# Moving one scratch tensor behind the gated product in on-chip memory: a hybrid convolution and attention layer on 8 cores

## What was changed

One allocation moves.

The line that allocates `halo32` goes from ahead of `h` to behind the tensors that lie over `g_hi` and `g_lo`.

```diff
         x_halo = x_gains[:, KD + KD * TC:].rearrange("p (k t) -> p k t", k=KD)
-        halo32 = sb("halo32", [P, KD, HX])
         h = sb("h", [P, KD, T])
         u_hi = sb("u_hi", [P, KD, TX], F32R)
         u_lo = sb("u_lo", [P, KD, TX], F32R)
...
         assert over[0] <= g_at + 4 * FT * OWN and over[1] <= g_at + 8 * FT * OWN
+        halo32 = sb("halo32", [P, KD, HX])
         k32, halo_q = sb("k32", [P, TX]), sb("halo_q", [P, QT, HALO_ROWS])
```

## The computation

```python
def reference(x, ...):
    u = rms_norm(x, norm_mix_g)
    gate_b, gate_c, hc, q, k, v = split(u @ w_in)          # 1024 -> 2304
    y_conv = gate_b * causal_dwconv(gate_c * hc, conv_w)   # short convolution, width 3
    q, k = rms_norm(q, q_norm_g), rms_norm(k, k_norm_g)    # per head of 64
    y_attn = sliding_window_attention(q, k, v, sinks, bias, d)   # window 128
    y = concatenate([rms_norm(y_conv, ...), rms_norm(y_attn, ...)])
    h = x + y @ w_out
    u = rms_norm(h, norm_ffn_g)
    up = causal_dwconv(u @ w_up, ffn_conv_w) + ffn_conv_b  # 1024 -> 2 * 2816
    g, val = up[..., :D_FF], up[..., D_FF:]
    return h + (silu(g) * val) @ w_down                    # 2816 -> 1024
```

## Baseline

| what | value |
|---|---|
| time, median of 3 runs | 306.88 us (306.81 to 307.19) |
| the profiled execution: its own time | 307.39 us |
| the profiled execution: span of the slowest core (core 5) | 305.4 us |
| spans of the 8 cores | 303.7 to 305.4 us |
| TensorE matmul busy | 300.4 us (98%) |
| VectorE busy | 238.7 us (78%) |
| ScalarE busy | 178.8 us (59%) |
| GpSimd busy | 67.3 us (22%) |
| granted TensorE clock | 1.0 on all cores (0.999 on core 4) |

### One profiled run, no edit

The page is one execution under the profiler, slowest core; times in us unless marked ns, Lnnn a source line. Parts: engine busy times, 40 slices in busy tenths (PEclk is TensorE's granted clock), DMA queues, the critical chain, the costliest instruction groups (busy, mean ns, idle before and its releaser), DMA issues.

```text
span 305.4 us, 5986 instructions; the slowest of 8 cores (303.7 to 305.4 us)
## 1 busy us (share of the span) xinstructions
PE 300.4 (98%) x2387; PEld 291.0 (95%) x2387; DVE 238.7 (78%) x439; ACT 178.8 (59%) x318; POOL 67.3 (22%) x48
## 2 busy tenths in 40 slices
PE   8999999999999999999999999999999999999996
PEld 6998888889999999999999999999999999999996
DVE  2697978798979885999999999999999965555510
ACT  4777876684657666766656656657667453333310
POOL 1000000000000001676466466466452000000000
PEclk9999999999999999999999999999999999999999
DMA  7988955226632853656646545555556569777300
GB/s 160 303 264 210 170 186 188 79 69 201 179 126 106 246 181 120 190 181 202 195 152 206 179 166 200 181 175 186 178 179 151 176 188 282 199 208 198 94 19 17
DMA packets 17271, 52.61 MB, mean 172 GB/s; under 512 B 1843, under 2 KB 4188, under 8 KB 17244
## 3 DMA queue, kind: packets, MB, share of 16 engines
q1 hardware_dynamic: 17200, 52.18, 57.0%
q10 hardware_dynamic: 44, 0.05, 0.1%
HBM read 51.16 MB, written 1.06 MB: 171 GB/s over the span
## 4 chain that ended last, share of the span: by engine, by line
PE 85%; DMA 7%; DVE 4%; SPq 2%; ACT 1%; issue 1%
PE psum L535 27%; PE psum L537 27%; PE psum L536 27%; DMA w_raw<-w_main 7%; PE psum L675 1%; DVE w_lo L428 1%; PE psum L652 1%; PE psum L631 1%; SPq L488 1%; PE psum L554 1%; SPq L484 1%; DVE w_lo L983 0%; DVE u_lo L1027 0%; DVE scratch L1033 0%; DVE scratch L1038 0%
## 5 line engine op out<-in xcount | busy, mean ns | idle before, releaser
L535 PE MATMUL psum<-u_hi,w_hi 128*128 128x258 f32 (+2 forms) x496 | 144.5, 291 | 0.3 <-DVE w_lo L428 0.2
L536 PE MATMUL psum<-u_lo,w_hi 128*128 128x258 f32 (+2 forms) x496 | 141.4, 285 | 0.0
L537 PE MATMUL psum<-u_hi,w_lo 128*128 128x258 f32 (+2 forms) x496 | 141.3, 285 | 0.0
L771 ACT ACTIVATE w_hi<-w_raw 128x1024 fp32r<-128x1024 f32 (+1 forms) x91 | 94.0, 1034 | 38.5 <-PE psum L537 32.8
L428 POOL TENSOR_TENSOR w_lo<-w_raw,w_hi 128x512 fp32r<-128x512 f32 x40 | 66.1, 1671 | 163.4 <-ACT w_hi L771 163.4
L428 DVE TENSOR_TENSOR w_lo<-w_raw,w_hi 128x1024 fp32r<-128x1024 f32 (+1 forms) x71 | 84.2, 1190 | 21.9 <-ACT w_hi L771 21.9
L535 PEld LDWEIGHTS psum<-u_hi,w_hi 128*128 128x128 f32 x496 | 94.0, 189 | 2.9 <-issue 1.4
L536 PEld LDWEIGHTS psum<-u_lo,w_hi 128*128 128x128 f32 x496 | 94.0, 190 | 0.3
L537 PEld LDWEIGHTS psum<-u_hi,w_lo 128*128 128x128 f32 x496 | 94.1, 190 | 0.0
L535 PE MATMUL psum<-g_hi,w_hi 128*128 128x256 f32 (+1 forms) x240 | 67.8, 283 | 0.0
L537 PE MATMUL psum<-g_hi,w_lo 128*128 128x256 f32 (+1 forms) x240 | 67.5, 281 | 0.0
(11 more groups left out here) (124 smaller groups left out, 206.5 us busy)
## 6 DMA issues: line engine op xcount, KB each, us to landing
w_raw<-w_main SPq DMA_DIRECT2D x67, 512.0 KB, 3.7
w_raw<-w_down SPq DMA_DIRECT2D x16, 448.0 KB, 4.3
w_raw<-w_down SPq DMA_DIRECT2D x8, 512.0 KB, 4.4
w_raw<-w_main SPq DMA_DIRECT2D x6, 256.0 KB, 7.0
bias<-bias_rows SPq DMA_DIRECT2D x2, 512.0 KB, 8.3
out<-h SPq DMA_DIRECT2D x8, 128.0 KB, 4.0
x_gains<-x SPq DMA_DIRECT2D x3, 260.0 KB, 7.0
x_gains<-x SPq DMA_DIRECT2D x1, 504.0 KB, 9.4
```

The costliest lines, as they stand in the source:

```text
L535: pe.matmul(o, hi, a_hi, start=first, stop=False)
L536: pe.matmul(o, hi, a_lo, start=False, stop=False)
L537: return pe.matmul(o, lo, a_hi, start=False, stop=last)
L771: act.activation(w_hi[:, u % SLOTS, 0:n], w_raw[:, u % RAW_SLOTS, 0:n], ACT.Copy).then_inc(w_hi_done, 1)
```

## A guess before measuring

The prediction took TensorE, full in the up- and down-projection, to bound the kernel. With 0 for TensorE and 0 for the six `halo32` instructions, 306.88 + 0 = 306.9 us, within 306.3 to 307.6 us.

## Measured

The kernel now needs 0.62% less time.

The changed kernel took 305.24 us (median; the fastest run 304.97 us) against 307.19 us for the kernel before, run beside it. The ratio is 0.9938, with a 95% interval of 0.9925 to 0.9951: faster by 0.6%, or about 1.9 us. One of the five executions of each kernel, 322.47 us before and 320.75 us after, was disturbed at a lowered clock and is left out of the ratio.

The account below looks back on a forecast made before the run.

Parts of the forecast that it names:

- TensorE bounds the stages where the moved tensors are read: Up-projection (120 to 150 us) and down-projection (240 to 270 us): TensorE busy 30.00 of 30 us, VectorE next with 28.49.
- no instruction, wait or byte changes: Whole kernel: the change adds and removes no instruction, wait, transfer or byte; it only moves where tensors start.
- the six instructions on `halo32`: Between 14 and 18 us, on the path to the first units' end: 3.9 us in all, shapes unchanged, term 0.
- TensorE's term is 0: Matmuls reading moved tensors: rows keep their place within 32 or 64 bytes, all take the same 119 ns; 0 us.
- a slower end could come from the subtraction into `g_lo`: VectorE, 22 pairs: its 1,526 ns might grow by 0.5 us each, ending near 311 us; chance of slower 0.12.
- a faster end could come only from the gaps of the first 120 us: First 120 us, where TensorE has small gaps: the only source of a faster end, no size given; chance 0.08.

## Review

### Why the prediction was wrong

**The main cause.** The kernel became faster because each matmul of the two long stages starts a little sooner behind the last: 116.7 ns in place of 118.3 in the down-projection (528 matmuls, 0.9 us) and 119.7 in place of 120.5 in the up-projection (1,056 matmuls, 0.8 us). That is 1.7 us of a measured gain of about 1.9 us. What sets this pace is the distance in memory, modulo 256 bytes, between the weights `w_hi` and `w_lo` that TensorE loads and the activations `u` or `g` that it streams. Taking 4,032 bytes out between them changed that distance by 64. Moving the activations by 64 bytes with `halo32` left in its old place gave the same gain (305.13 us, ratio 0.9942), and so did moving the split weights by 192 bytes and everything behind them by 256, which makes the distance the same and leaves the activations where they were modulo 256 (305.05 us, ratio 0.9943). When weights and activations moved together by 64 bytes, the paces stayed those of the kernel before, 118.3 and 120.5 ns (read in stretches at the full clock only, as the clock was lowered in the rest of that run).

**That TensorE bounds the stages where the moved tensors are read: right.** It was busy for 115.00 of 115 us of the up-projection in both kernels. Just for that reason every nanosecond of pace comes out in the time.

**That no instruction, wait or byte changes, and that the six instructions on `halo32` keep their length: right.** They took 682, 609 and 676 ns on average after, 682, 610 and 679 ns before. Up to 116.5 us, where all of them and the whole first half lie, both kernels are level on core 1.

**That TensorE's term is 0, since the offset within 64 bytes stays and the matmuls "all take the same 119 ns, within a few ns": wrong.** This step failed, and with it the sum: TensorE's term measured 1.7 us less and not 0. It had two faults. First, it took alignment as the one way in which an address can matter, and looked at one tensor by itself. With `u_hi`, `g_hi` and `g_lo` at multiples of 128 bytes from `w_hi` the kernel took 307.58 us, slower than before, and the pace followed the distance between two operands. Second, it waved through "a few ns". With 1,584 matmuls behind one another in the two stages, 1 ns is 1.6 us, or 0.5% of the time, while the range left 0.6 us below the forecast. Nor was the spread small: in the up-projection of the kernel before, on core 1, single intervals ran from 115 to 129 ns. The count of matmuls over a stretch of 30 us is rough by about 1% besides, as matmuls at its edges are counted on both sides: it gave 119 ns for the up-projection, and the starts give 120.5.

**That a slower end could come from the subtraction into `g_lo`, if its 1,526 ns hung on an address: it did not happen.** Its mean is 1,524 ns after, and still VectorE is not what is waited for. In the view of VectorE's groups of the kernel after between 120 and 220 us it is idle for 1.2 us before the 35 instructions that read a finished unit:

```profile
L1202 DVE TENSOR_TENSOR g_lo<-scratch,g_hi 128x256 fp32r<-128x256 f32 x17 | 25.9, 1524 | 0.0
...
L1182 DVE TENSOR_TENSOR psum<-psum,rstd_ffn 128x258 f32<-128x258 f32 x35 | 15.1, 430 | 1.2 <-PE psum L537 0.5
```

**That a faster end could come only from the gaps of the first 120 us: wrong.** On core 1 the two kernels were level there. Averaged over the 8 cores the up-projection began at 110.6 us before and at 110.4 us after, and that start does not follow the distance: it was 110.0 us with 64 bytes put ahead of `h` in the changed kernel, which took 307.3 us. The gain came from the stages that were called full. A busy share of 100% says that there is no gap between matmuls, not that they run at their best pace.

**A sum that holds for all kernels.** The change of each pace times 1,056 and 528 matmuls gives the change of time within 0.2 us. With 96 bytes ahead of `h` in the changed kernel: 0.58 * 1.056 + 0.33 * 0.528 = 0.8 us slower than before, measured 307.58 - 306.81 = 0.8 us. With 64 bytes there: -0.24 * 1.056 + 1.66 * 0.528 = 0.6 us slower, measured 307.3 - 306.81 = 0.5 us. With `g` alone moved by 64 bytes: 0.8 us of the up-projection gained and 0.9 us lost in the down-projection, measured 306.75 against 306.81 us.

**What stays open.** No run shows what clashes inside the chip when a weight row is loaded while an activation row streams. Four distances were tried for each stage out of the eight that are 32 bytes apart, so 32 for `g` and 160 for `u` are only the best of those tried. That the paces differ less in the up-projection (119.7 to 121.1 ns) than in the down-projection (116.7 to 120.0) may be because rows of `u` lie 1,544 bytes apart, so that the distance walks by 8 bytes from row to row, while those of `g` lie 1,024 apart and keep it. It may also be because `u_lo`, which one pass of three reads, lies 64 bytes further from the weights modulo 256 than `u_hi`. Both were only argued.

### What to carry to other kernels

Where TensorE is full for long and reloads its weights for every matmul, the order and sizes of allocations are a free setting: here 64 bytes more between weights and activations moved the pace by 2.8% in one stage (116.7 to 120.0 ns). Read the pace as the start-to-start time over hundreds of matmuls, stage by stage, since group means hardly show it (the mean duration of a matmul on `g_hi` went from 283 to 281 ns). And when any edit changes the size of a tensor that lies between the two, hold this distance fixed by padding before the edit is judged, or a gain or loss that has nothing to do with its purpose will be put down to it. Here the unused bytes alone spread the time from 305.05 to 307.58 us, 0.8%.

### What the runs showed of the hardware

- TensorE's pace at a granted clock of 1.00, with 128 x 128 fp32r weights loaded for every matmul of 256 columns, was 116.7, 118.3, 118.7 or 120.0 ns at distances of 32, 224, 128 and 96 bytes (modulo 256) from its weights to its activations, the same on all 8 cores. Moving everything by 64 bytes left the pace as it was (118.3 ns), and so did 256 or 4,096 bytes more between the two (116.7 ns).
- In stretches at a granted clock of 0.81 no difference showed. With distances that at the full clock give 120.5 and 119.7 ns, 92 matmuls touched a window of 12 us in both kernels. So such layouts are to be compared in stretches at the full clock.
- The Trainium skill, "SBUF — State Buffer", section "SBUF: two separate sides", says that on the engine side only the port pair shared by VectorE and GpSimd is contended and that TensorE never waits on anyone. The traces agree as far as other engines go, since the intervals repeat alike on all cores whatever the loads do. But TensorE's pace hangs on how its own two operands lie to each other: 116.7 against 120.0 ns.
- The same page of the Trainium skill, section "Operand start alignment", lets an operand start at any multiple of its element size and adds that this is about legality, not speed. In these runs rounder starts brought no speed: with operands at multiples of 128 bytes from `w_hi` the kernel took 307.58 us, with operands 32 bytes past one 305.24 us. What did move the time is the distance between the two operands.
